# x fetched in column pieces between weight tiles at the start, and the last block of a residual kernel split by token halves at the end

### What does this kernel compute?

```python
def first_block(x, norm_mix_g, w_in, ...):
    h = x
    for layer in range(DEPTH):
        u = _rmsnorm(h, norm_mix_g[layer])
        proj = jnp.einsum('bsd,de->bse', u, w_in[layer])
        ...

def trunk_layer(...):
    ...
    h2 = rmsnorm(x, g_norm2) * (1 + sc2) + sh2
    x = x + gt2 * conv_ffn(h2, rows, GRID_W, w_up, conv_w, conv_b, w_down)
    return x, ctx

def second_block(...):
    ...
    return rmsnorm(x, g_final)
```

### Which lines change?

At the start x comes in four loads of 512 columns for both token halves, the first ahead of every weight tile and the others ahead of tiles 1, 2 and 3; the identity and the first 96 columns of the vectors go out on ScalarE's DMA queue, the rest of the vectors later. TensorE makes eight products of the identity with itself, transposes two steps, makes five more such products, and begins tile 0; the other six steps follow tiles 0, 1 and 2 in pairs. At the end, the last block of `dn2_2` runs all its chunks for token half 0 and then all for half 1, the evacuation of the block before it is placed behind the split of its last tile, and each token half has its own gate, norm, scaling and stores (two stores of 1024 columns, then four of 512). ScalarE's preload of the root's table moves from the first block to the second.

```diff
         HOOKS = {0: (0,), 1: (1, 2), 2: (3,), 3: (4, 5), 4: (6,), 5: (7,)}
-        LAST = ((0, 0), (0, 1), (1, 0), (1, 1))
+        HOOKS_X = {-1: (0,), 0: (1,), 1: (2, 3), 2: (4, 5), 3: (6, 7)}
+        X_COLS = D // 4
+        LAST_0 = ((0, 1024), (1024, 2048))
+        LAST_1 = ((0, 512), (512, 1024), (1024, 1536), (1536, 2048))
+        LAST_0_ACT, LAST_1_ACT = (0,), (1,)
...
                 return (4, 5, 6, 7, 0, 1, 2, 3)
+            if j == 0:
+                return (2, 3, 4, 5, 6, 7, 2, 3)
             return ((4, 5, 6, 7) if j == 2 else (2, 3, 5, 7)) * 2
...
                                 src = t_in["w_down2b"][n, :, t * TW:t * TW + w]
+                            if p.name == "in1" and isinstance(i, int) and i == 0 and b == 0 and 1 <= t < 4:
+                                x_piece(t)
                             tile(src, p, i, p.main_at(b, t))
...
-            load(ca[:, 0:P], t_in["const_a"][:, 0:P], "ident")
-            for t in range(TC):
-                load(h[:, t, :], t_in["x"][t * P:(t + 1) * P, :], f"x{t}")
-            load(vec[:, :], t_in["vec"], "vec")
+
+            def x_piece(n):
+                cols = slice(n * X_COLS, (n + 1) * X_COLS)
+                load(h[:, :, cols], t_in["x"][:, cols].rearrange("(t p) c -> p t c", p=P), f"x{n}")
+
+            x_piece(0)
...
                     load(wf[:, :, :, :], t_in["w_fourier"], "wf")
+                    load(vec[:, NV_FIRST:], t_in["vec"][:, NV_FIRST:], "vec_rest")
                 if p.name == "out1":
...
                     stream(p)
-            for n, (t, c) in enumerate(LAST):
-                sp.wait_ge(B["fin_done"] if n % 2 else B["fin_act"], n // 2 + 1)
-                sp.dma_start(out[t * P:(t + 1) * P, c * 1024:(c + 1) * 1024], h[:, t, c * 1024:(c + 1) * 1024]).then_inc(ld["out"], 16)
-            sp.wait_ge(ld["out"], 16 * len(LAST))
+            for t, pieces, on_act in ((0, LAST_0, LAST_0_ACT), (1, LAST_1, LAST_1_ACT)):
+                for n, (c0, c1) in enumerate(pieces):
+                    if n in on_act:
+                        sp.wait_ge(B["fin_act"], t + 1)
+                    else:
+                        sp.wait_ge(B["fin_done"], (len(LAST_0) - len(LAST_0_ACT)) * t + sum(m not in on_act for m in range(n + 1)))
+                    sp.dma_start(out[t * P:(t + 1) * P, c0:c1], h[:, t, c0:c1]).then_inc(ld["out"], 16)
+            sp.wait_ge(ld["out"], 16 * (len(LAST_0) + len(LAST_1)))
...
+            def keep_awake(times):
+
+                for _ in range(times):
+                    pe.matmul(PSA[:, 7, 0:P], ident, ident, start=True, stop=True)
+
+            def by_halves(p, i, b, nblk):
+
+                pe.wait_ge(acc_free, nblk - 1)
+                for tt in range(TC):
+                    s_ = slice(tt * P, (tt + 1) * P)
+                    for t in range(p.per_block):
+                        wh, wl = weights(p, i, b, t)
+                        for kk in range(2):
+                            k = 2 * t + kk
+                            if k >= p.k:
+                                continue
+                            c = slice(kk * 512, kk * 512 + 512)
+                            mm = product(PSA[:, p.bank(b) + tt, :], ahi[:, k, s_], alo[:, k, s_], wh[:, c], wl[:, c], k == 0, k == p.k - 1)
+                        if tt:
+                            mm.then_inc(tile_used, 1)
+                    if not tt:
+                        mm.then_inc(B["last_half"], 1)
+
...
                         new = first and b == 0
+                        if p.name == "dn2_2" and b == p.blocks - 1:
+                            by_halves(p, i, b, nblk)
+                            continue
                         for t in range(p.per_block):
...
                         pe.wait_ge(u_ready, 8 * j + n - 1)
-                    if n >= 4 and j != 1:
+                    if j == 0 and n >= 6:
+                        pe.wait_ge(u_ready, n - 5)
+                    elif n >= 4 and j > 1:
                         pe.wait_ge(u_ready, 8 * j + n - 3)
+                    if j == 0 and n % 2 == 0:
+                        pe.wait_ge(ld[f"x{n // 2}"], 16)
                     for kk in range(2):
...
             pe.wait_ge(ld["ident"], 16)
-            for t in range(TC):
-                pe.wait_ge(ld[f"x{t}"], 16)
-            transposes(0, range(4))
-            stream(BY["in1"], u0=0, between=rest_of_transposes(BY["in1"], 0))
+            keep_awake(8)
+            transposes(0, (0, 1))
+            keep_awake(5)
+            stream(BY["in1"], u0=0, between={(0, t): lambda t=t: transposes(0, (2 * t + 2, 2 * t + 3)) for t in range(3)})
...
+            def last_deviation(t):
+
+                act.wait_ge(varr, len(SUMMED) + t)
+                AF(stat[:, 6, 2 + t:3 + t], stat[:, 6, t:t + 1], ACT.Sqrt, scale=1.0 / D, bias=cst[:, 63:64]).then_inc(stdd, 1)
+
+            def last_scaled(t, pieces, on_act):
+
+                act.wait_ge(B["inv_done"], t + 1)
+                for n in on_act:
+                    c0, c1 = pieces[n]
+                    ins = AF(h[:, t, c0:c1], hg[:, t, c0:c1], ACT.Copy, scale=stat[:, 6, 2 + t:3 + t])
+                ins.then_inc(B["fin_act"], 1)
+
...
                     AF(z[:, 1, nb, :], PSA[:, b0 + 1, :], func).then_inc(acc_free, 1)
-                if p.name in SUMMED:
+                if p.name == "dn2_2" and nb == p.blocks - 1:
+                    act.wait_ge(h_part, PARTED.index(p.name) * 4 + nb + 1)
+                    part_square(p.name, nb, 0)
+                    last_deviation(0)
+                    last_scaled(0, LAST_0, LAST_0_ACT)
+                    act.wait_ge(acc_free, p.blk0 + nb + 1)
+                    part_square(p.name, nb, 1)
+                    last_deviation(1)
+                    last_scaled(1, LAST_1, LAST_1_ACT)
+                elif p.name in SUMMED:
                     act.wait_ge(h_part, PARTED.index(p.name) * 4 + nb + 1)
...
                                 first[t]()
-                            if t - (p.lead - 1) in parts(p):
+                            if p.name == "dn2_2" and b == p.blocks - 1:
+                                if t == p.per_block - 1:
+                                    evacuate(p, i, b - 1)
+                            elif t - (p.lead - 1) in parts(p):
                                 one_part = parts(p)[t - (p.lead - 1)]
...
-            between = {"in1": {(0, 7): mix_squares}, "dn1_3": ctx_norm, "inC": lat_norm}
+            between = {"in1": {(0, 7): mix_squares}, "dn1_3": ctx_norm, "inC": lat_norm, "dn2_2": {(1, 2): lambda: root_table(2)}}
+            act.dma_start(ca[:, 0:P], t_in["const_a"][:, 0:P]).then_inc(ld["ident"], 16)
+            act.dma_start(vec[:, 0:NV_FIRST], t_in["vec"][:, 0:NV_FIRST]).then_inc(ld["vec"], 16)
             start()
...
                 if p.name == "in1":
-                    first = {t: lambda ns=ns: transposes_hi(0, v_("g_mix"), None, ns) for t, ns in HOOKS.items()}
+                    first = {t: lambda ns=ns: transposes_hi(0, v_("g_mix"), None, ns) for t, ns in HOOKS_X.items()}
                 elif p.name == "up1_0":
...
                 elif p.name == "dn2_2":
-                    first = {p.lead - 1: lambda: (flush(), root_table(2))}
+                    first = {p.lead - 1: flush}
                 else:
             at_once(before)
-            deviation(6)
-            act.wait_ge(B["inv_done"], 1)
-            for t, c in LAST[0::2]:
-                AF(h[:, t, c * 1024:(c + 1) * 1024], hg[:, t, c * 1024:(c + 1) * 1024], ACT.Copy, scale=stat[:, 6, 2 + t:3 + t]).then_inc(B["fin_act"], 1)
...
                         two.then_inc(acc_free, 1)
-                if p.evac == "gres":
+                if p.name == "dn2_2" and nb == p.blocks - 1:
+                    cols = slice(nb * NBLK, (nb + 1) * NBLK)
+                    for t in range(TC):
+                        if t == 0:
+                            dve.wait_ge(B["last_half"], 1)
+                        else:
+                            dve.wait_ge(tile_used, end)
+                        ch.link(TT(gtmp[:, t, :], PSA[:, b0 + t, :], gtb[:, cols], ALU.mult))
+                        ins = TT(h[:, t, cols], gtmp[:, t, :], h[:, t, cols], ALU.add)
+                        if t == 0:
+                            ins.then_inc(h_part, 1)
+                            dve.wait_ge(h_part, PARTED.index(p.name) * 4 + nb + 1)
+                        else:
+                            ins.then_inc(acc_free, 1)
+                            dve.wait_ge(acc_free, p.blk0 + nb + 1)
+                        ch.link(TT(hg[:, t, cols], h[:, t, cols], gfin[:, cols], ALU.mult))
+                        last_norm(t, *((LAST_1, LAST_1_ACT) if t else (LAST_0, LAST_0_ACT)))
+                elif p.evac == "gres":
                     dve.wait_ge(tile_used, end)
...
+            def last_norm(t, pieces, on_act):
+
+                dve.wait_ge(sq_part, 8 * len(SUMMED) - 1 + t)
```

(35 more changed lines are left out.)

### Where does the old version spend its time?

The page is one execution under the profiler, slowest core; times in us unless marked ns, Lnnn a source line. Parts: engine busy times, 40 slices in busy tenths (PEclk is TensorE's granted clock), DMA queues, the critical chain, the costliest instruction groups (busy, mean ns, idle before and its releaser), DMA issues.

```text
span 2467.5 us, 31394 instructions
## 1 busy us (share of the span) xinstructions
PE 2406.0 (98%) x12100; PEld 2033.4 (82%) x12100; DVE 1703.5 (69%) x2101; ACT 1125.5 (46%) x1365; POOL 0.2 (0%) x4
## 2 busy tenths in 40 slices
PE   8998999999999999999999998989999999999997
PEld 6887888888888888878778887777888888888886
DVE  5435678877878876648467646765688758875785
ACT  5435555445345455544454443243444434443443
POOL 0000000000000000000000000000000000000000
PEclk9999999999999999999999999989999999999999
DMA  8661677888887877549369865036466666666664
GB/s 297 195 194 62 241 260 282 294 272 296 289 282 277 306 279 264 172 141 392 126 226 349 286 194 184 1 97 193 154 188 189 195 206 189 190 191 195 188 184 132
DMA packets 136181, 533.77 MB, mean 216 GB/s; under 512 B 18928, under 2 KB 19056, under 8 KB 122880
## 3 DMA queue, kind: packets, MB, share of 16 engines
q1 hardware_dynamic: 136064, 532.16, 65.2%
HBM read 529.99 MB, written 2.11 MB: 216 GB/s over the span
## 4 chain that ended last, share of the span: by engine, by line
PE 92%; DVE 4%; ACT 2%; issue 1%; DMA 1%; SPq 0%; ACTq 0%; DVEq 0%
PE PSA L703 22%; PE PSA L606 18%; PE PSA L607 17%; PE PSA L608 17%; PE PSA L699 6%; PE PSA L706 6%; DMA raw<-in_w_in 1%; PE PSA L741 1%; PE PSA L1035 1%; PE PSA L924 1%; DVE XX L1884 0%; PE PSA L1036 0%; PE PSA L651 0%; PE PSA L886 0%; DVE u L1742 0%
## 5 line engine op out<-in xcount | busy, mean ns | idle before, releaser
L1618 DVE TENSOR_TENSOR wlo<-raw,whi 128x1024 fp32r<-128x1024 f32 x788 | 933.5, 1218 | 397.3 <-ACT whi L1147 395.9
L1147 ACT ACTIVATE whi<-raw 128x1024 fp32r<-128x1024 f32 x788 | 800.6, 1052 | 506.3 <-DMA raw<-in_w_down 183.9
L703 PE MATMUL PSA<-u,whi 128*128 128x512 f32 x2400 | 573.8, 391 | 0.0
L703 PEld LDWEIGHTS PSA<-u,whi 128*128 128x128 f32 x2400 | 440.8, 188 | 85.3 <-DVE u L1742 0.2
L606 PE MATMUL PSA<-whi,u 128*128 128x512 f32 x1088 | 428.8, 394 | 6.5 <-DVE zl L1984 2.2
L607 PE MATMUL PSA<-wlo,u 128*128 128x512 f32 x1088 | 426.4, 392 | 0.0
L608 PE MATMUL PSA<-whi,u 128*128 128x512 f32 x1088 | 426.3, 392 | 0.0
L606 PE MATMUL PSA<-whi,ahi 128*128 128x512 f32 x856 | 333.4, 389 | 0.0
L607 PE MATMUL PSA<-wlo,ahi 128*128 128x512 f32 x856 | 333.0, 389 | 0.0
L608 PE MATMUL PSA<-whi,alo 128*128 128x512 f32 x856 | 333.0, 389 | 0.0
L606 PEld LDWEIGHTS PSA<-whi,u 128*128 128x128 f32 x1088 | 206.3, 190 | 54.1 <-issue 4.1
(11 more groups left out here) (281 smaller groups left out, 1412.6 us busy)
## 6 DMA issues: line engine op xcount, KB each, us to landing
raw<-in_w_up SPq DMA_DIRECT2D x300, 512.0 KB, 4.2
raw<-in_w_in SPq DMA_DIRECT2D x208, 512.0 KB, 4.4
raw<-in_w_down SPq DMA_DIRECT2D x192, 512.0 KB, 4.2
mod_slot<-in_w_mod_rows SPq DMA_DIRECT2D x90, 1024.0 KB, 6.4
raw<-in_w_out SPq DMA_DIRECT2D x64, 512.0 KB, 3.7
raw<-in_w_down2b SPq DMA_DIRECT2D x20, 512.0 KB, 4.4
raw<-in_w_mod SPq DMA_DIRECT2D x12, 512.0 KB, 4.3
h<-in_x SPq DMA_DIRECT2D x2, 1024.0 KB, 6.1
```

What stands on the lines that cost most here:

```text
L703: mm = pe.matmul(both, wh[:, c], u_pair[:, k, :], start=k == 0, stop=k == KD - 1)
L1147: AF(whi[:, n % SLOTS, 0:w], raw[:, n % SLOTS, 0:w], ACT.Copy).then_inc(hi_done, 1)
L1618: TT(wlo[:, n % SLOTS, 0:w], raw[:, n % SLOTS, 0:w], whi[:, n % SLOTS, 0:w], ALU.subtract).then_inc(lo_done, 1)
```

### How long did it take before?

| what | before |
|---|---|
| median of three runs | 2467.39 us |
| the profiled execution: its own time, its span | 2469.23 us, 2467.5 us |
| TensorE matmul busy | 2406.0 us (98%) |
| VectorE busy, ScalarE busy | 1703.5 us (69%), 1125.5 us (46%) |
| TensorE busy from 14.10 to 40.00 us, and from 2405.00 to 2453.90 us | 25.89 of 25.90 us, 48.89 of 48.90 us |
| TensorE busy from 2453.90 us to the end | 0.00 of 13.60 us |
| DMA from 0 to 9 us, from 9 to 12.6 us | 287 GB/s, 421 GB/s |
| four transposes between products at 17.12 us, in the chain of waits | 0.43 us |
| issue to landing: identity (64 KB), half of x (1024 KB) | 1.9 us, 6.1 us |

### Faster or slower?

The kernel needs nearly the same time, 0.27% less.

The changed kernel took 2461.53 us in the median of 20 runs (2459.2 to 2469.01), the kernel before 2468.97 us in 20 runs taken beside it (2463.22 to 2474.41). The ratio is 0.9973 with a 95% interval of 0.9964 to 0.9982: the kernel is faster by 4.4 to 8.9 us.

The account below looks back on a forecast made before the run. The prediction took TensorE (98% busy) to bound the kernel, with gains at its two idle ends arriving in full: 2467.4 - 3.1 (start) - 4.8 (end) = 2459.5 us, range 2456 to 2463, chance 0.84 faster.

Parts of the forecast that it names:

- 3.1 us at the start: Before TensorE's first product: 4.6 us earlier, less 0.9 us for more transposes and about 0.6 us for late tiles, net 3.1 us.
- 4.8 us at the end: After TensorE's last product: 8.8 us would stand instead of 13.6, through token half 1's shorter chain and smaller stores.
- both ends lie wholly on the path: TensorE's idle 14.1 us before its first product and 13.6 us after its last: a gain at either arrives in full.
- the way to 2468 us: Strongest counter-case: late splits of tiles 2 to 4 and smaller x pieces eat the start's gain, last block starves TensorE.
- The first product near 9.5 us: At the start: transposes begin at about 5 to 6 us, first product near 9.5 us instead of 14.11, 4.6 us earlier.
- 0.9 us for eight more transposes behind the first product: In the first stream, a loss: eight more transposes at 0.11 us each between products give back 0.9 us.
- 0.6 us for late splits: In the first stream, a loss of about 0.6 us: ScalarE evacuates two steps between tile splits, tiles 2 to 4 late.
- the four stores of 256 KB: At the end, after the first scaling: four 256 KB stores instead of four of 512 KB, about 5.5 us with issue and landing.
- The moved table preload as a term of that sum: In the end's chain: token half 1 loses the 1.28 us table load, as the root's table is fetched after the last Silu.

### Why the prediction came out as it did

The main cause of the gain is the end. Working the last block of the last stream by token halves, with smaller stores, cut the stretch from TensorE's last product to the end of the span from 13.6 us to 8.1 us. With the end changed alone and the start as before, that stretch was again 8.1 us and the ratio to the kernel before 0.9975 (0.9963 to 0.9988), against 0.9973 (0.9964 to 0.9982) for the whole change. With the start changed alone it was 13.6 us, as before, and the ratio 0.9988 (0.9974 to 1.0002).

The forecast was 2459.5 us, made of a gain of 3.1 us at the start and 4.8 us at the end. The median came to 2461.53 us. The sum looks good, but its parts are not: the traces show 0.4 us for the start and 5.5 us for the end, 5.9 us against a forecast gain of 7.9 us. That the medians still differ by 7.4 us is in part luck for the forecast: an error of 2.7 us at the start and one of 0.7 us the other way at the end partly cancel, and the medians differ by 1.5 us more than the traces account for. Most of the 2.0 us between 2461.53 us and the forecast is its starting point, 2467.4 us from three runs, where twenty runs gave 2468.97 us.

**That both ends lie wholly on the path: right.** TensorE's last stretch (from the table load at 1767.21 us before and at 1770.89 us after to the last product) took 686.7 us in both, so no tile came late in the last block though its first half asks for all six tiles in half the time, and the 5.5 us at the end arrive in full. Of the way to 2468 us that the forecast named, the late splits and the smaller pieces of x eating the start's gain and the last block starved of its tiles, the first half nearly happened and the second did not.

**The first product near 9.5 us: wrong, and this is the step that failed.** The forecast let x's transposes begin at 5 to 6 us and left out that eight products of the identity stand ahead of them in TensorE's order. These begin when the identity lands, at 4.06 us, and last 3.8 us, so the transposes began at 7.63 us and the first weight product at 11.76 us. With the eight products taken out and nothing else changed, the transposes began at 5.42 us and the first weight product at 9.73 us, which is where the forecast had it; tile 4 and the rest of the first stream followed 1.8 us earlier. They were meant to raise TensorE's clock ahead of the real work. A change of pace is seen in the records: transposes of the kernel before that followed one another took 0.22 us each from 8.95 us on, and 0.11 us each between later products. This rests on the pace alone: the granted clock that the profile gives for 9.0 to 12.6 us is 1.00. The Trainium skill, page "TensorE: Matmul & The Clock Gate", section Part 1, holds that half rate, 1.2 GHz, is the default state and that activity releases it to 2.4 GHz; by their pace these two rows agree. But without the eight products only the first weight product was stretched, 0.51 us, and from then on they came 0.24 us apart: eight transposes and the five identity products behind them, from 5.42 us on, had been enough. The kernel before reached 0.23 us a product behind 16 transposes and no identity product at all.

**0.9 us for eight more transposes behind the first product: right.** Where the transposes between tiles doubled from four to eight, a tile took 3.62 to 3.77 us from start to start instead of 3.20 us. With x's steps moved behind the splits, so that no split came late, tile 4 began 13.72 us behind the first product against 12.80 us in the kernel before: 0.92 us.

**0.6 us for late splits: right in kind, too small; it was 1.1 us.** TensorE paused before tile 4, with 1.18 us from the last product of tile 3 to the next instead of 0.23 us. ScalarE works in order, and the split of tile 4 stood behind two steps of x whose transposes TensorE made only after tile 2; four splits then ran without waiting for data. With these steps moved behind the splits the pause was gone and tile 4 began 1.1 us earlier in relation to the first product (13.72 us behind it instead of 14.79 us). Of the 1.1 us the pause before tile 4 is 0.95 us; the rest fell on tile 2. Together: 2.35 us won at the first product, 0.36 us left at tile 4, 0.43 us behind the stream.

**4.8 us at the end: right in kind, 0.7 us too small.** The first quarter was to be scaled 3.3 us after the last product; its store went out after 3.5 us. What was mis-sized is the stores: for the four stores of 256 KB 5.5 us with issue and landing were forecast, and 4.6 us were measured. Before, the four of 512 KB took 7.0 us. The 2.4 us between them are close to what half the bytes would give: 1.05 MB less at the 400 GB/s or so of the stores before is 2.6 us by estimate. What the cut of half 1 into four pieces instead of two adds to this was not tried.

**The moved table preload as a term of that sum: wrong reason.** With the preload put back where it was, the stretch stayed at 8.1 us, because the fetch of 1.28 us then fell into half 0's chain, which TensorE's work on half 1 covers. Moved alone in the kernel before, it took 0.9 us off and not 1.28 us, since a VectorE product of 1.23 us came to light beneath it. The Trainium skill, page "ScalarE: Activation LUTs", section What ACT_TABLE_LOAD costs, puts the load itself at about 1283 ns and adds a drain of about 1380 ns for every switch. The record of 1.28 us agrees with the first; the second does not show here: in the kernel before, the load began 0.02 us after the squares and the root 0.01 us after the load. What the load is worth still depends on what stands in its shadow.

What stays open: the ratio allows 4.4 to 8.9 us and the traces account for 5.9 us (5.5 and 0.4). Whether the rest of the difference of medians (7.4 us) is more than spread was not settled.

### What carries over to other kernels?

A warm-up placed ahead of the first real work in an in-order engine delays that work by whatever is left of it when the data lands. Here 3.8 us of it held x's transposes up by 2.2 us, of which 1.8 us were still there at the end of the first stream, and the products ran at the fast pace without it. Splitting the last block by rows pays because most of what follows the last product (gate, squares, scaling, the bytes to store) halves with it, and whatever half 0 still has to fetch is hidden: 13.6 us became 8.1 us. When one engine alternates between two kinds of work, put what is ready ahead of what waits for another engine: of the 2.0 us of lead lost over the first four tiles such an order took 1.1 us.

### What did the runs show of the hardware that was not expected?

One stage of attention heads in the middle, the same instructions in every kernel here, took between 35.7 and 43.4 us from one execution to the next, more than the whole change brings. It is measured from ScalarE's table load near 1594 us to the next one, and its mean granted clock goes with it:

| kernel | stage | us | mean granted clock |
|---|---|---|---|
| the end alone | 1596.72 to 1632.45 | 35.7 | 0.95 |
| without the eight identity products | 1594.73 to 1630.49 | 35.8 | 0.95 |
| steps of x behind the splits | 1592.17 to 1627.93 | 35.8 | 0.95 |
| before | 1594.47 to 1632.69 | 38.2 | 0.83 |
| before, with the table preload moved | 1594.28 to 1632.50 | 38.2 | 0.83 |
| the start alone | 1594.81 to 1635.83 | 41.0 | 0.79 |
| changed kernel | 1594.41 to 1637.75 | 43.3 | 0.71 |
| changed, with the table preload put back | 1594.56 to 1637.91 | 43.4 | 0.71 |

Busy time by stretch of the kernel before (PE, PEld, DVE, ACT, POOL, then granted clock, DMA share, GB/s):

```profile
1600.00:1610.00 10.00, 8.09 (x37) 5.69 (x36) 9.25 (x26) 0.98 (x2) 0.00 (x0) 1.00 0.01 2
1610.00:1620.00 10.00, 8.59 (x51) 7.05 (x49) 5.59 (x18) 3.46 (x12) 0.00 (x0) 1.00 0.00 0
1620.00:1630.00 10.00, 8.14 (x28) 7.19 (x28) 4.85 (x9) 3.88 (x8) 0.00 (x0) 0.50 0.00 0
```

and of the changed kernel:

```profile
1600.00:1610.00 10.00, 9.53 (x28) 6.54 (x26) 7.75 (x23) 0.63 (x1) 0.00 (x0) 0.61 0.01 2
1610.00:1620.00 10.00, 10.00 (x34) 8.43 (x34) 3.59 (x12) 1.43 (x5) 0.00 (x0) 0.53 0.00 0
1620.00:1630.00 10.00, 7.13 (x35) 5.95 (x35) 5.79 (x16) 3.02 (x9) 0.00 (x0) 0.81 0.00 0
```

At the lower level, 1.2 GHz (0.50), TensorE's records get longer, and in the changed kernel's profiled execution the clock fell earlier and for longer. In the kernel before the fall came as TensorE stood still for a while: from 1618 to 1620 us it was busy for 0.59 of 2 us, and the clock read 0.99 there and 0.50 in the next 2 us. In the changed kernel it fell between 1602 and 1604 us (0.56) with no such pause ahead: from 1594 to 1602 us TensorE was busy for 7.37 us, in the kernel before for 7.38 us, with a clock of 1.00 in both, and there the clock stayed at 1.00 from 1602 to 1604 us. So its busy time just before does not tell when the clock falls; what does was not tried.

This closes the account of the two spans, which differ by only 1.8 us: 5.5 us won at the end and 0.4 us at the start, 5.1 us lost in this stage, 1.4 us won from there to the next table load near 1770 us (133.1 against 134.5 us), and 0.4 us lost between 197 and 1594 us.
